# The second MLP matrix as seven block products of eight, for two token thirds, with block sums added in DRAM

**Profiler page.** One profiled execution on the slowest core, in us unless ns is written; L12 is line 12 of the kernel. 1 busy time (PEld: TensorE's weight loads), 2 busy tenths in 40 slices (PEclk: granted clock), 3 DMA queues, 4 the chain that ended last, 5 costly groups with the idle time before them and its releaser, 6 DMA issues.

```text
span 2077.4 us, 31426 instructions
## 1 busy us (share of the span) xinstructions
PE 2062.6 (99%) x12692; PEld 1977.6 (95%) x12692; DVE 1208.6 (58%) x2502; ACT 606.9 (29%) x1313; POOL 59.5 (3%) x105
## 2 busy tenths in 40 slices
PE   9999999999999999999999999999999999999999
PEld 7788998899999999999989999999999999999998
DVE  5465532276666676655665635687656656566563
ACT  5633200033333333321232314332322313123131
POOL 1000000000000000000000000000000000000000
PEclk9999999999999999999999999999999999999999
DMA  6232323334323234336443452101211112111122
GB/s 219 78 124 84 119 66 97 123 121 130 110 94 120 89 110 130 115 130 229 145 140 123 168 180 71 32 14 38 72 31 62 51 32 71 31 62 32 51 62 84
DMA packets 173085, 199.39 MB, mean 96 GB/s; under 512 B 9824, under 2 KB 144760, under 8 KB 172944
## 3 DMA queue, kind: packets, MB, share of 16 engines
q1 hardware_dynamic: 159568, 148.36, 23.3%
q0 software_dynamic: 13376, 49.05, 6.1%
HBM read 144.02 MB, written 53.37 MB: 95 GB/s over the span
## 4 chain that ended last, share of the span: by engine, by line
PE 93%; DVE 4%; ACT 1%; DMA 1%; issue 1%; SPq 0%; ACTq 0%; DVEq 0%
PE ps_dense L338 26%; PE ps_mlp L361 18%; PE ps_mlp L1316 11%; PE ps_mlp L1317 11%; PE ps_mlp L1318 11%; PE ps_out L1191 4%; PE ps_mlp L338 4%; PE ps_scores L1164 3%; PE ps_turn L1145 2%; PE ps_turn L1141 1%; PE ps_scores L1236 1%; DVE w_lo L325 1%; PE ps_scores L1242 1%; PE ps_scores L1241 1%; DMA w_raw<-in_w_in 1%
## 5 line engine op out<-in xcount | busy, mean ns | idle before, releaser
L338 PE MATMUL ps_dense<-act_hi,w_lo 128*128 128x352 f32 (+2 forms) x1152 | 380.6, 330 | 0.2 <-DVE act_lo L404 0.2
L338 PE MATMUL ps_dense<-act_hi,w_hi 128*128 128x352 f32 (+2 forms) x1152 | 380.1, 330 | 0.0
L338 PE MATMUL ps_dense<-act_lo,w_hi 128*128 128x352 f32 (+2 forms) x1152 | 379.1, 329 | 0.0
L1316 PE MATMUL ps_mlp<-u_hi,w_lo 128*128 128x352 f32 x768 | 248.3, 323 | 0.1
L1317 PE MATMUL ps_mlp<-u_lo,w_hi 128*128 128x352 f32 x768 | 246.4, 321 | 0.0
L1318 PE MATMUL ps_mlp<-u_hi,w_hi 128*128 128x352 f32 x768 | 246.2, 321 | 0.0
L338 PEld LDWEIGHTS ps_dense<-act_lo,w_hi 128*128 128x128 f32 x1152 | 216.8, 188 | 3.5 <-issue 3.0
L338 PEld LDWEIGHTS ps_dense<-act_hi,w_lo 128*128 128x128 f32 x1152 | 216.8, 188 | 1.6 <-DVE act_lo L404 0.6
L338 PEld LDWEIGHTS ps_dense<-act_hi,w_hi 128*128 128x128 f32 x1152 | 216.8, 188 | 0.7
L505 ACT CAST w_hi<-w_raw 128x512 fp32r<-128x512 f32 x176 | 107.4, 620 | 335.8 <-PE ps_mlp L1318 320.4
L2265 DVE TENSOR_TENSOR y_T<-y_T,ps_mlp 128x352 f32<-128x352 f32 x192 | 99.3, 520 | 172.8 <-PE ps_mlp L1318 171.9
(11 more groups left out here) (349 smaller groups left out, 3971.1 us busy)
## 6 DMA issues: line engine op xcount, KB each, us to landing
w_raw<-in_w_ff SPq DMA_DIRECT2D x64, 512.0 KB, 3.6
w_raw<-in_w_in SPq DMA_DIRECT2D x56, 512.0 KB, 4.6
gates<-stage POOLq DMA_DIRECT2D x24, 528.0 KB, 4.0
stage<-gates SPq DMA_DIRECT2D x16, 528.0 KB, 3.7
negc_rows<-neg_cumsum SPq DMA_DIRECT2D x8, 792.0 KB, 7.6
rotated<-stage POOLq DMA_DIRECT2D x8, 536.0 KB, 3.0
fox_out_T<-fox_stage POOLq DMA_DIRECT2D x8, 528.0 KB, 4.9
ret_gate_T<-gates SPq DMA_DIRECT2D x8, 528.0 KB, 4.7
```

Source lines behind the costliest of these rows:

```text
L338: mm = nc.tensor.matmul(bank(n)[:, 0:w], lhs[:, k, m0:m0 + P], rhs[:, k, c:c + w], start=(x == 0), stop=(x == 3 * kc - 1))
L1316: nc.tensor.matmul(out, b[:, k, :], hi(k), start=(start and k == 0), stop=False)
```

**Starting point.**

- time, median of 3: 2076.8 us (2076.43 to 2078.94)
- the profiled execution's own time, its span: 2079.09 us, 2077.4 us
- TensorE (PE) busy: 2062.6 us, 99%, 12692 matmuls
- VectorE (DVE) busy: 1208.6 us, 58%
- ScalarE (ACT) busy: 606.9 us, 29%
- GpSimd (POOL) busy: 59.5 us, 3%
- chain that ended last: PE 93%, DVE 4%, ACT 1%, DMA 1%
- `u_steps` matmuls (128x352): 3 x 768, mean 321 to 323 ns each

**Computes.**

```python
def merge_and_mlp(h, ret_o, fox_o, ga, gb, w_ret_out, w_fox_out, w_o, norm2_g, w_ff1, w_ff2):
    m = jax.nn.sigmoid(ga) * (ret_o @ w_ret_out) + jax.nn.sigmoid(gb) * (fox_o @ w_fox_out)
    h = h + m @ w_o
    u = jax.nn.relu(rmsnorm(h, norm2_g) @ w_ff1)      # D_MODEL 1024 -> D_FF 4096
    return h + (u * u) @ w_ff2                        # D_FF 4096 -> D_MODEL 1024
```

**Modification.** In the six middle groups (1 to 6) the second matrix is handled in four quads. A quad takes two output columns (2 x 128 channels) as the rows, and the four 128-channel slices of `u` two by two as the columns, of a 2x2 block matrix; thirds 0 and 1 of the tokens are the two block columns of the right side. Seven products (`P1` to `P7`, 6 matmuls each) over sums of weight blocks and sums of `u` blocks replace eight of 6 matmuls. Third 2 is computed as before (`t0`, `t1`, 12 matmuls each). The weight sums overwrite the raw weights (`weight2_sums`), so a quad splits four halves where two columns split two. The `u` forms are made in the second pair of each group by GpSimd (`u_form1`), VectorE and ScalarE, and are kept where `yT` had thirds 0 and 1; the running sum of these two thirds is moved to a DRAM buffer (`yacc`). The four block sums of a quad are made in SBUF (`staging`) by ScalarE, VectorE and GpSimd and added to `yacc` by transfers that accumulate. Before the last group's second half `yacc` is read back. The core of the diff:

```diff
+    yacc = dram("y_sums", (KC, P, 2 * 352))
+    _, yform = arena([("to_y_forms", [P, 10592], F32), ("u_forms", [P, KC, TOUT], F32R)])
...
+    QUADS = 4
+    PRODUCTS = (("t0", "t1", "P1", "P5", "P6", "P3", "P7", "P2", "P4"),) + 3 * (("t0", "t1", "P1", "P6", "P5", "P7", "P2", "P3", "P4"),)
+    QUAD_READS = (("t0", "t1", "P6", "P5", "P3", "P7", "P2", "P4"),) + 3 * (("t0", "t1", "P6", "P5", "P7", "P2", "P3", "P4"),)
+    STAGED = ("C11", "C22", "C12", "C21")
...
     def half_used(n):
         g, x = half_place(n)
+        if x >= 16 and 0 < g < G_LAST:
+            r, z = divmod(x - 16, 4)
+            return max(quad_done(g, r, name) for name in (("P2",), ("P4",), ("P6", "P3"), ("P5", "P7"))[z])
...
# SyncE: the last group reads the sums back
+            if g == G_LAST:
+                sp.wait_ge(mm_done, quad_done(g - 1, QUADS - 1, "P4"))
+                for b in range(4):
+                    sp.wait_ge(c_out[b], 16 * quads_before(g, 0))
+                for o in range(KC):
+                    sp.dma_start(yT[:, o, 0:704], yacc[o]).then_inc(y_back, 16)
...
# GpSimd
+        for o in range(KC):
+            pool.wait_ge(bank_free, down_read(0, 3 * o + 2))
+            pool.dma_start(yacc[o], yT[:, o, 0:704]).then_inc(y_keep, 16)
+        pool.wait_ge(y_keep, 16 * KC)
+        def u_form1(g):
+            pool.wait_ge(u_lo, 12 * g + 6)
+            for b in range(4):
+                wait(pool, c_out[b], 16 * quads_before(g, 0))
+            for c in range(2):
+                nc.gpsimd.tensor_tensor(staging(2 + c), u_third(uh, c, 0), u_third(ul, c, 0), ALU.add)
+                nc.gpsimd.tensor_tensor(staging(c), u_third(uh, c, 1), u_third(ul, c, 1), ALU.add).then_inc(t1_f, 1)
+                pool.wait_ge(t1_f, 4 * (g - 1) + 2 * c + 1)
+                nc.gpsimd.tensor_tensor(staging(c), staging(c), staging(2 + c), ALU.subtract).then_inc(t1_f, 1)
+            for c in range(2):
+                pool.wait_ge(t1_h, 2 * (g - 1) + c + 1)
+                nc.gpsimd.tensor_tensor(u_third(ul, c, 1), staging(c), u_third(uh, c, 1), ALU.subtract).then_inc(t1_l, 1)
+        def add_out(g, r, name):
+            b = STAGED.index(name)
+            pool.wait_ge(bank_free, quad_read(g, r, {"C11": "P2", "C22": "P7", "C12": "P3", "C21": "P4"}[name]))
+            o, j = 2 * r + (name[1] == "2"), int(name[2]) - 1
+            pool.dma_start(yacc[o][:, 352 * j:352 * j + 352], staged(name), accum_op=ALU.add).then_inc(c_out[b], 16)
+        for g in range(1, G_LAST):
+            u_form1(g)
+            for r in range(QUADS):
+                pool.wait_ge(f_rd, 2 * quads_before(g, r) + 2)
+                pool.wait_ge(bank_free, quad_read(g, r, "P6"))
+                nc.gpsimd.tensor_tensor(staged("C21"), staged("C21"), relu[:, 1, :], ALU.add).then_inc(c_add, 1)
+                for name in (("C12", "C22", "C11", "C21") if r == 0 else ("C22", "C11", "C12", "C21")):
+                    add_out(g, r, name)
...
# TensorE
+        def product(out, n, side, hi, lo, start=True, stop=True):
+            a, b = half_cols(wh, n), half_cols(wl, n)
+            for c in range(2):
+                k = 2 * side + c
+                nc.tensor.matmul(out, b[:, k, :], hi(c), start=(start and c == 0), stop=False)
+                nc.tensor.matmul(out, a[:, k, :], lo(c), start=False, stop=False)
+                mm = nc.tensor.matmul(out, a[:, k, :], hi(c), start=False, stop=(stop and c == 1))
+            mm.then_inc(mm_done, 1)
...
+        def quad(g, r):
+            n = half_no(g, 16 + 4 * r)
+            forms = 6 * (g - 1)
+            for i, name in enumerate(PRODUCTS[r]):
+                out = quad_bank(g, r, name)
+                quad_bank_free(g, 9 * r + i - 6)
+                if name == "t0":
+                    pe.wait_ge(half_l, n + 1)
+                    pe.wait_ge(u_lo, 12 * g + 10)
+                    u_steps(out, n, 2)
+                elif name == "t1":
+                    pe.wait_ge(half_l, n + 2)
+                    u_steps(out, n + 1, 2)
+                elif name == "P1":
+                    block_product(out, n, 0, 0, 0)
+                elif name == "P2":
+                    pe.wait_ge(u_lo, 12 * g + 12)
+                    block_product(out, n, 1, 2, 0)
+                elif name == "P3":
+                    pe.wait_ge(u_lo, 12 * g + 11)
+                    pe.wait_ge(half_l, n + 3)
+                    block_product(out, n + 2, 1, 2, 1)
+                elif name == "P4":
+                    pe.wait_ge(tf_l, forms + 6)
+                    form_product(out, n + 1, 1, 2)
+                elif name == "P5":
+                    pe.wait_ge(half_l, n + 4)
+                    pe.wait_ge(t1_l, 2 * g)
+                    block_product(out, n + 3, 1, 0, 1)
+                elif name == "P6":
+                    pe.wait_ge(half_l, n + 3)
+                    pe.wait_ge(tf_l, forms + 3)
+                    form_product(out, n + 2, 0, 0)
+                elif name == "P7":
+                    pe.wait_ge(half_l, n + 4)
+                    pe.wait_ge(tf_l, forms + 4)
+                    form_product(out, n + 3, 0, 1)
...
         def group(g):
             pair(g, 0)
             pair(g, 1)
-            for o in range(KC):
-                n = half_no(g, 16 + o)
-                pe.wait_ge(half_l, n + 1)
-                for x, j in enumerate(LAST_THIRDS):
-                    if o == 0:
-                        pe.wait_ge(u_lo, 12 * g + 10 + x)
-                    u_steps(down_bank(g, 3 * o + x), n, j)
+            for r in range(QUADS):
+                quad(g, r)
...
# ScalarE, in pair 1 of a middle group (casts of the forms), and after it
+            if p and g < G_LAST:
+                for c in range(2):
+                    act.wait_ge(t1_f, 4 * (g - 1) + 2 * c + 2)
+                    nc.scalar.copy(u_third(uh, c, 1), staging(c)).then_inc(t1_h, 1)
...
+        def quad(g, r):
...
+            half_hi(act, after)
+            copy_out(relu[:, 0, :], g, r, "P1")
+            wait(act, c_out[STAGED.index("C21")], 16 * k)
+            act.wait_ge(tf_l, 6 * (g - 1) + 4)
+            copy_out(staged("C21"), g, r, "P7")
+            half_hi(act, after + 1)
...
# VectorE, in pair
+            forms = p and g < G_LAST
+            if forms:
+                weight2_sums(g, 0)
             dve.wait_ge(mm_done, pair_done(g, p, 7))
             nc.vector.tensor_tensor(psum[:], psum[:], b["a"], ALU.add).then_inc(bank_free, 1)
...
             square_sum(0)
+            if forms:
+                dve.wait_ge(u_sq, 4 * (2 * (g - 1) + p) + 2)
+                forms_two(g, 1, 0)
             half_lo(dve, n + 10)
...
+            if forms:
+                form_lo(g, 0, 1)
+                form_lo(g, 1, 1)
+                dve.wait_ge(u_sq, 4 * (2 * (g - 1) + p) + 3)
+                forms_two(g, 0, 0)
             dve.wait_ge(mm_done, pair_done(g, p, 10))
             nc.vector.tensor_tensor(relu[:, 1, :], psum[:], b["c"], ALU.add).then_inc(bank_free, 1)
             u_low(us + 5, f0, 1, 0)
             dve.wait_ge(bank_free, pair_read(g, p, 8))
             square_sum(1)
+            if forms:
+                half_lo(dve, n + 11)
+                dve.wait_ge(u_sq, 4 * (2 * (g - 1) + p) + 4)
+                nc.vector.tensor_tensor(vsum[:], usq[:, 1, :], staging(1), ALU.subtract).then_inc(tf_f, 1)
+                link(dve, nc.vector.tensor_tensor(psum[:], u_third(uh, f0, 0), staging(0), ALU.subtract), ch)
+                nc.vector.tensor_tensor(psum[:], psum[:], u_third(ul, f0, 0), ALU.add).then_inc(tf_f, 1)
             u_low(us + 6, f1, 0, 1)
+            if forms:
+                form_lo(g, 0, 0)
+                form_lo(g, 1, 0)
...
+        def quad(g, r):
...
+            if r:
+                weight2_sums(g, r)
+            y_third(g, r, 0)
+            if r:
+                half_lo(dve, n + 2)
+                half_lo(dve, n + 3)
+            else:
+                form_lo(g, 2, 1)
+                form_lo(g, 2, 0)
+            y_third(g, r, 1)
+            half_lo(dve, after)
+            dve.wait_ge(f_rd, 2 * k + 1)
+            bank_sum(common, part, "P6")
+            dve.wait_ge(bank_free, quad_read(g, r, "P6"))
+            bank_sum(more, common, "P5")
+            dve.wait_ge(bank_free, quad_read(g, r, "P5"))
+            if r == 0:
+                block_sum("C12", more, "P3")
+            dve.wait_ge(f_rd, 2 * k + 2)
+            block_sum("C22", more, "P7")
+            block_sum("C11", part, "P2")
+            if r:
+                block_sum("C12", more, "P3")
+            half_lo(dve, after + 1)
+            dve.wait_ge(c_add, k + 1)
+            bank_sum(staged("C21"), staged("C21"), "P4")
+            if r == QUADS - 1:
+                half_lo(dve, after + 2)
                 weight_sum3(g + 1, 0)
                 weight_sum1(g + 1, 0)
+                half_lo(dve, after + 3)
...
+        def weight2_sums(g, r):
+            n = half_no(g, 16 + 4 * r)
+            k = 4 * quads_before(g, r)
```

(136 more changed lines are left out.)

49 lines of the change are left out of this document (36 added, 13 removed).

**Outcome.** The edit cost 1.2% of the run time.

The kernel after takes 2102.78 us (median of 4 runs, 2101.9 to 2106.26), beside 2077.87 us for the kernel before: a ratio of 1.0123 with a 95% interval of 1.011 to 1.0135, 1.2% slower. The profiled execution took 2101.9 us, its span is 2100.2 us (before: 2077.4).

What follows compares the result with a forecast made beforehand. VectorE's chain in each middle group's second pair was taken to bound the kernel: 4.2 us lost against 3.8 gained a group, unpriced GpSimd sums and adding transfers only adding. Forecast 2082 us, a little slower, range 2062 to 2106.

Steps and rivals of the forecast that it cites:

- The gain: TensorE in the MLP's middle groups: 24 matmuls fewer at 0.160 us save 3.8 us a group, 23 us in six groups, at most.
- VectorE pays: VectorE in a middle group: some 23 us more work, 75 of 84 us; the four quads carry it, 8.7 us beside TensorE's 10.5.
- The second pair can't: Second pair of a middle group: VectorE's chain lets P6 start after 30.5 us, TensorE would be there after 26.7; 3.8 us lost.
- The 0.4 us put down to the second quad: Second quad of a middle group: TensorE loses about 0.4 us more, making 4.2 lost against 3.8 gained.
- GpSimd's sums, for which no row has a price: GpSimd's sums, with the adding transfers: no measured row prices them, so no size given; they can only add to the loss.
- The adding transfers: Transfers that add block sums in DRAM: no row prices them, no size given; they can only add to the loss.
- The way to the other side: Form chain overlaps better than counted, TensorE waits only 1 us per group: about 2060 us; faster was given 0.37.

**Why the prediction was right, and what it mis-sized.**

The main cause: in the second pair of each middle group VectorE has more to do than TensorE's time allows, and TensorE waits for it. The larger part is VectorE's own new work, as the prediction had it; GpSimd's eight sums come on top, because they stretch VectorE's operations beside them to twice their length. Four kernels price the parts:

| kernel | a middle group | time |
|---|---|---|
| the forms of `u`, GpSimd's sums among them, and the first quad's weight sums cut to 8 columns; read-back of the sums behind the weights | 84.6 us | 2056.74 us |
| whole forms, but ScalarE copies and VectorE operations in place of GpSimd's sums; read-back behind the weights | 89.0 us | 2084.05 us |
| the change; read-back behind the weights | 91.0 us | 2098.45 us |
| the change | 91.0 us | 2102.78 us |

The kernel before had 88.1 us a group and 2077.87 us. So VectorE's own work cost 27 us, GpSimd's sums 14 and the place of the read-back 4, against 21 that the change saves without all that.

Now the steps of the prediction. Steps 0 to 10 are those of a pair, and step 9 needs a PSUM bank that VectorE reads; P1 to P7 are the products of a quad, and P6 is the first over sums of `u`.

- *The gain: 24 matmuls a group, 3.8 us, 23 us in all.* Right, a little high: 3.5 us a group (88.1 less 84.6), and 20.7 us below the kernel before.
- *VectorE pays, 75 us of a group's 84, and the quads can carry it.* The quads carried it: TensorE waited in none but a group's first. VectorE's busy time of a group was 75.4 us, but that agreement is luck: some 4 us of it is the stretch beside GpSimd. With GpSimd's sums cut to 8 columns it was 71.5.
- *The second pair can't: P6 starts 30.5 us after the pair where TensorE could start it after 26.7, and 4.2 us are lost against 3.8 gained.* Right, in mechanism and size, for what was counted. With GpSimd's sums cut to 8 columns P6 started 31.1 us after the pair, and with the forms cut too, when it waited for nothing, after 27.0. A group lost 4.4 us (89.0 less 84.6). The 0.4 us put down to the second quad were not there.
- *GpSimd's sums, for which no row has a price, can only add.* This is the term that was mis-sized. The prediction's own sum, six times 4.2 less 3.8 us, ends at 2079; the 3 us up to 2082 stand in no step of it, and the sums cost about 13: with them cut to 8 columns the kernel took 2089.8 us instead of 2102.8. Eight operations of VectorE take 9.52 us beside GpSimd and 5.54 when its work is thin. Of these 4.0 us a group 2.0 reach TensorE, as VectorE had idled between some of them; P6 started 33.1 us after the pair instead of 31.1. The same additions on a tile of their own in the kernel before gave the same stretch (1.15 us for 0.69) and cost no time there, as VectorE had gaps. Only operations with two SBUF operands were stretched; one that reads a PSUM bank took 0.51 us as ever. The Trainium skill says in "SBUF — State Buffer", "SBUF: two separate sides", that a VectorE instruction with two SBUF inputs and a GpSimd instruction that reads SBUF share a pair of ports, and that the one that starts first holds it for its whole instruction. The trace agrees that they hinder each other, 1.3 us beside GpSimd and 0.69 alone; it does not bear out the whole instruction, as one of each took 1.36 us in turn, less than the 0.69 and 0.95 that they take undisturbed.
- *The clock was not in the sum.* It mattered less than it looks. After the wait at step 9 (2.55 us, 3.2 in one group) 10 to 12 matmuls started 0.29 us apart instead of 0.16 in four of six groups, and in a fifth they came behind P6. But from the end of that wait to the start of P6 it was 13.0 us in every group, with such a stretch or without, since P6 waits for VectorE. Only the stretch behind P6 cost its group 1.5 us, and one in the last group 1.6.
- *The last group was not in the sum.* The eight loads that bring the sums back stood in the queue ahead of weights: one wait of 4.7 us and 1.6 of half speed. With the loads behind the weights that wait is gone (2098.45 us).
- *The adding transfers can only add.* In the middle groups they don't: with one row of 128 moved, the waits at step 9 and P6 were the same. The last group's wait fell from 4.6 to 1.7 us, as its read-back waits for them.

Together: six groups that take 91.0 us instead of 88.1 are 17, the stretch behind P6 1.5 and the last group 6.3: 25 us, beside 24.9 measured. The direction was earned, as the change without GpSimd's sums and with the read-back moved is still 0.27% slower; that 2102.8 lies inside the range is owed to the range's width, as the largest of the terms left out was 13 us and had no price.

*The way to the other side*, 2060 us, needed a form chain that overlaps. It was not there in the change; but with ScalarE and VectorE in place of GpSimd, another order of VectorE's operations and one more tile the kernel took 2070.4 us, 0.36% below the kernel before.

What stays open: why a wait of 2 to 3 us was followed by half speed in some groups and not in others, and why the last group's wait grew to 6.1 us when GpSimd's sums were cut.

**What to carry to other kernels.**

Before an engine gets a task because it is idle, look at which operands its neighbour has in that stretch: GpSimd beside VectorE operations on two SBUF tiles is not free. Saving on the engine that is always busy pays only as far as the engine that feeds it has room in that very stage, and where that engine is full, another order of its work may only move the wait; take work off it, or look for the next buffer that holds it up. Before a stretch at half speed is counted as a loss, look at what TensorE waits for next: if that is another engine's result, the loss may be covered already. Where nothing covers it, several short waits can be cheaper than one long one: two waits of 0.72 and 0.85 us made into one of 1.97 brought half speed to three of six groups, and the kernel from 2070.4 to 2076.65 us. And a load that is needed late goes behind the ones that are needed soon.

**What the runs showed of the hardware.**

- GpSimd suffers too: its 128x352 addition took 1.28 to 1.40 us beside VectorE's operations on two SBUF tiles and 0.95 beside those that read PSUM. Cut to 8 columns it took 0.53 to 0.67 us when it began during such an operation of VectorE, and 0.20 when VectorE stood idle.
- An adding transfer of 176 KB to DRAM landed 4.8 us after its issue, and issuing one kept GpSimd 0.87 us (four took 3.5).
- After a wait of TensorE the lower clock came up to 1.5 us late: behind one wait of 2.55 us ten matmuls started 0.16 us apart first, then a dozen 0.29 apart. In one of the six groups it came only behind the later wait at P6, and in one not at all. With GpSimd's sums replaced, it came once behind four waits of 0.56 to 1.15 us within 14 us, and in five groups with the same waits it did not.
